# Reordering VectorE's queue in the first attention, and VectorE's and ScalarE's queues around the second block's output projection

**Profile.** How to read it: one execution, slowest core, us unless ns; L and a number is a source line. 1 busy time by engine, 2 the same in 40 slices (tenths; PEclk the granted TensorE clock), 3 DMA queues, 4 the chain that set the end, 5 groups by cost and what they waited for, 6 DMA issues and landing times.

```text
span 1776.9 us, 27509 instructions
## 1 busy us (share of the span) xinstructions
PE 1703.4 (96%) x11564; PEld 1500.6 (84%) x11564; DVE 1172.0 (66%) x1288; ACT 939.5 (53%) x1057; POOL 225.3 (13%) x209
## 2 busy tenths in 40 slices
PE   6999998999899999899989999999999999999999
PEld 3887886888589787688879989899999999989998
DVE  2547668899865766889987576564446756655443
ACT  5435545877544455588764463454436555445342
POOL 0420020000025002001006302000001700210000
PEclk9999998999889999899999999999999999999999
DMA  9975586999845237599947435556645634536551
GB/s 362 347 261 190 207 316 239 368 375 373 295 152 190 72 120 264 204 375 376 355 156 251 141 119 182 165 175 213 212 168 179 212 120 143 181 128 214 190 189 72
DMA packets 207305, 393.28 MB, mean 221 GB/s; under 512 B 6128, under 2 KB 143344, under 8 KB 191312
## 3 DMA queue, kind: packets, MB, share of 16 engines
q1 hardware_dynamic: 204768, 381.71, 62.1%
q0 software_dynamic: 1712, 7.50, 1.1%
q10 hardware_dynamic: 704, 2.33, 0.4%
HBM read 390.46 MB, written 1.05 MB: 220 GB/s over the span
## 4 chain that ended last, share of the span: by engine, by line
PE 77%; DVE 9%; ACT 4%; issue 4%; POOL 4%; DMA 1%; SPq 0%; POOLq 0%; DVEq 0%; ACTq 0%
PE ps L570 22%; PE ps L571 21%; PE ps L572 21%; DVE low L1950 3%; PE ps L668 2%; ACT whi L1357 2%; POOL TB L2838 1%; DMA AR<-in_w_ada 1%; PE ps L873 1%; PE ps L687 1%; PE ps L841 1%; DVE small L2013 1%; PE ps L856 1%; PE ps L588 1%; PE ps L1007 1%
## 5 line engine op out<-in xcount | busy, mean ns | idle before, releaser
L1950 DVE TENSOR_TENSOR low<-raw,whi 128x2048 fp32r<-128x2048 f32 x310 | 715.1, 2316 | 377.2 <-ACT whi L1357 375.6
L1357 ACT ACTIVATE whi<-raw 128x2048 fp32r<-128x2048 f32 x310 | 591.2, 1913 | 321.9 <-PE ps L572 289.0
L570 PE MATMUL ps<-Hh,whi 128*128 128x256 f32 x1536 | 438.5, 285 | 0.0
L571 PE MATMUL ps<-Hl,whi 128*128 128x256 f32 x1536 | 434.4, 283 | 0.0
L572 PE MATMUL ps<-Hh,low 128*128 128x256 f32 x1536 | 434.4, 283 | 0.0
L570 PE MATMUL ps<-whi,Hh 128*128 128x256 f32 (+1 forms) x896 | 291.2, 325 | 21.0 <-DVE low L1950 7.8
L570 PEld LDWEIGHTS ps<-Hh,whi 128*128 128x128 f32 x1536 | 294.3, 192 | 14.1 <-issue 13.6
L571 PEld LDWEIGHTS ps<-Hl,whi 128*128 128x128 f32 x1536 | 294.5, 192 | 0.5
L572 PEld LDWEIGHTS ps<-Hh,low 128*128 128x128 f32 x1536 | 294.4, 192 | 0.0
L571 PE MATMUL ps<-low,Hh 128*128 128x256 f32 (+1 forms) x896 | 286.6, 320 | 0.0
L572 PE MATMUL ps<-whi,Hl 128*128 128x256 f32 (+1 forms) x896 | 286.4, 320 | 0.0
(11 more groups left out here) (327 smaller groups left out, 2159.6 us busy)
## 6 DMA issues: line engine op xcount, KB each, us to landing
raw<-in_w_gu SPq DMA_DIRECT2D x80, 1024.0 KB, 5.1
raw<-in_w_ff SPq DMA_DIRECT2D x66, 1024.0 KB, 5.0
raw<-in_w_in SPq DMA_DIRECT2D x58, 1024.0 KB, 6.0
raw<-in_w_d SPq DMA_DIRECT2D x40, 1024.0 KB, 5.0
raw<-in_w_gate SPq DMA_DIRECT2D x32, 1024.0 KB, 5.4
ada<-in_w_ada SPq DMA_DIRECT2D x16, 1024.0 KB, 6.9
raw<-in_w_out SPq DMA_DIRECT2D x16, 1024.0 KB, 5.0
AR<-in_w_ada SPq DMA_DIRECT2D x13, 1024.0 KB, 8.8
```

What stands on the lines that cost most here:

```text
L570: pe.matmul(out, lhs[0], rhs[0], start=start, stop=False)
L571: pe.matmul(out, lhs[0], rhs[1], start=False, stop=False)
L1357: act.activation(wide(i, whi), wide(i, raw), ACT.Copy).then_inc(*up("w_hi", i))
L1950: dve.tensor_tensor(wide(i, low), wide(i, raw), wide(i, whi).bitcast(F32), ALU.subtract).then_inc(*up("w_lo", i))
```

**Timings so far.**

| what | value |
|---|---|
| median of 3 runs | 1776.78 us (1776.42 to 1778.45) |
| profiled execution | 1778.69 us, span 1776.9 us |
| mean granted TensorE clock | 0.982 |
| PE busy | 1703.4 us (96%) |
| VectorE (DVE) busy | 1172.0 us (66%) |
| ScalarE (ACT) busy | 939.5 us (53%) |
| mean DMA rate | 221 GB/s |

**Reference program.**

```python
def first_block(x, ...):
    for l in range(DEPTH):                       # DEPTH = 2
        h = _layer_norm(x) * (1.0 + sc1) + sh1
        mix = _mixer(h, w_in[l], ...)            # both attentions, gates, w_pa, w_pb, w_o
        x = _layer_norm(DN_ALPHA * x + g1 * mix, ln1_g[l], ln1_b[l])
        ...                                      # mixture of experts
def _mixer(h, ...):
    proj = h @ w_in                              # q, k, v of both attentions, and 2048 columns of gates
    out_a = _global_gqa(qa, ka, va)              # 8 heads, softmax over 256 keys
    ...                                          # 4 heads, each with 3 groups of 256 keys and one softmax
    merged = g_a * (out_a @ w_pa) + g_b * (out_b @ w_pb)
    return merged @ w_o

def hybrid_layer(x, mem, ...):                   # second block, two layers
    ...
    x = x + merged @ w_out
    a, g = jnp.split(rms_norm(x, norm_ffn_g) @ w_ffn_in, 2, axis=-1)
    return x + (jax.nn.silu(a) * g) @ w_ffn_out
```

**Change tried.** VectorE's queue in the first block's attention: `scored(1)` moves ahead of `next_gate(0)`; the copies `turned(0, 0)` and `turned(0, 1)` move ahead of `divided(1)` and `gate(1)`; `turned(2, 0)` and `turned(2, 1)` move ahead of `divided(3)` and `gate(3)`. In the second block ScalarE makes the high half of the unit four places after `out 1` ahead of its part of the lift of tile 0, not behind it, and VectorE does `add("out", 1)` between the low halves behind `out 1` and `out 2`. TensorE's, GpSimd's and the DMA queue's programs are as before. Both layers of both blocks run this code.

```diff
@@ program_act, second_block
                 taken("B", l, "out", 0)
+                taken("B", l, "out", 1)
                 lift(sid, g, None, 0)
-                taken("B", l, "out", 1)
                 taken("B", l, "out", 2)
                 taken("B", l, "out", 3)
@@ program_dve, first_block
                 scored(0)
                 divided(0)
                 gate(0)
+                scored(1)
                 next_gate(0)
-                scored(1)
+                turned(0, 0)
+                turned(0, 1)
                 divided(1)
                 gate(1)
-                for g in range(3):
-                    turned(0, g)
+                turned(0, 2)
                 turned(1, 0)
...
                 gate(2)
                 divided(2)
                 scored(3)
+                turned(2, 0)
+                turned(2, 1)
                 divided(3)
                 gate(3)
-                for g in range(3):
-                    turned(2, g)
+                turned(2, 2)
                 turned(3, 0)
@@ program_dve, second_block
                 taken("B", l, "out", 1)
+                add("out", 1, out_of)
                 taken("B", l, "out", 2)
-                add("out", 1, out_of)
                 taken("B", l, "out", 3)
```

**Predicted.** TensorE, 96% busy, was taken to bound the kernel, so its standing around the moved work counts. Terms -5.7 - 0.8 + 3.9 - 4.2 = -6.8 us gave 1770.0 us, within 1766 to 1775.

**Outcome.** About level: a run takes 0.4% less time than it did.

The changed kernel takes 1770.24 us (median of 5 runs, 1767.05 to 1772.21), the kernel before in the same rounds 1777.3 us (1776.42 to 1778.83). The ratio is 0.996 with a 95% interval of 0.9947 to 0.9973: 7.1 us less, and clear of no change.

The account below looks back on a forecast made before the run.

Parts of the forecast that it names:

- Layer 1 of the attention, forecast -5.7 and -0.8 us: First attention, layer 1: first pair loses 3.31 us stall and half-speed stretch, saving 5.7; third pair loses a 0.8 us wait.
- a new wait for the division: Layer 1's attention, first pair: TensorE newly waits some 0.3 us for division, already counted in the 5.7 us saved.
- Layer 0, forecast +3.9 us: First attention, layer 0: transpositions wait for banks VectorE empties later, losing 1.8 us at first pair, 2.1 at third.
- a little to win: First attention, layer 0: called "little to win", TensorE's old wait of 0.47 us.
- The second block, forecast -4.2 us: Second block: TensorE's waits for normalised rows and a low half go, saving 2.1 us per layer, 4.2 together.
- Both waits should go: Second block: TensorE's 1.55 us wait for normalised rows and 0.7 us wait for a low half both vanish.
- The way to no gain: Layer 0's two new stalls, about 2 us each, bring half clock, some 3 us each; time stays at 1776 us.

**Why the prediction was right, and where its terms were off.**

**The main cause.** The kernel fell from 1777.3 to 1770.24 us because TensorE no longer stands idle in layer 1 of the first attention. Before, it waited 3.31 us for VectorE's copy of the first turned probabilities, which stood behind a low half (VectorE's 2.3 us subtraction that makes the low part of a float32 weight), the second pair's maxima, its division and a gate's copy. It then ran at half the clock (granted 0.50, 1.2 GHz) until about 602.4 us. With the new order in layer 1 alone, and nothing else changed, the kernel took 1769.29 us against 1776.58 us, ratio 0.9957 (0.9943 to 0.9971), which is as much as the whole change gave. The other two parts roughly cancel: alone, layer 0's new order took 2.5 us more and the second block's two moves 1.6 us less than the kernel before, by the medians. The forecast was 1770.0 us with 1766 to 1775.

The terms below are also measured by offsets: how much earlier or later the same instruction starts in the profile of the changed kernel than in that of the kernel before, at the two ends of a stretch.

**Layer 1 of the attention, forecast -5.7 and -0.8 us.** The forecast was that both the stall and the half clock behind it go at the first pair of heads, and a wait of 0.8 us at the third. That is what came. The offsets show -6.0 us at the first pair and -0.8 us at the third. The 0.3 us by which a new wait for the division was to spoil the first did not show: TensorE's matmuls wait for nothing there. With only the maxima moved ahead, the stall was 1.70 us, the granted clock stayed at 1.00, and 4.3 us of the 6.0 were already won: 1.6 us of shorter stall and 2.7 us of speed. So the two causes were priced rightly, about 3.3 us of standing and 2.7 us of half speed. The price of half speed is not fixed, though: in the profile of the kernel with layer 0 alone reordered, where layer 1 still waited 3.29 us, the pair took 1.1 us less than in the kernel before, as the half clock ended one group of eight matmuls sooner. The Trainium skill, "TensorE: Matmul & The Clock Gate", Part 1, says that a hardware monitor sets the array's clock by how busy it has lately been, and that it has just the two states 1.2 and 2.4 GHz; the trace agrees as to the two states, 0.50 behind the stall before and 1.00 without it, but idle time in the profile does not tell when they change, as the last section shows.

**Layer 0, forecast +3.9 us.** The forecast was a loss, because TensorE would wait for PSUM banks (the eight buffers it writes into) that VectorE now empties later. The mechanism was right, the size too large. The ring of banks gives the third part's transposition the banks of the gate and of the modulation sum; with these emptied after the copies and the division, TensorE stands 1.75 us in each of two pairs. With the gates' copies ahead of the probabilities' copies, and all else as in the change, both waits were gone. The term measures +3.1 us (1.3 and 1.8) by the offsets, and the new order in layer 0 alone gave 1779.3 against 1776.83 us, 2.5 us more (ratio 1.0011, 1.0001 to 1.002). It was mis-sized mostly at the first pair, 1.8 us put and 1.3 measured: there the old wait of 0.47 us, called a little to win, was left out of the sum. At the third pair 2.1 us were put and 1.8 measured.

**The second block, forecast -4.2 us.** This term was the most mis-sized: 2.1 us per layer were forecast, 1.4 measured. The forecast was that two waits of TensorE go, one for a low half and one for the normalised rows behind the addition. "Both waits should go" was wrong for the second. The wait for normalised rows shrank from 1.55 to 0.76 us only. The addition came 2.2 us earlier, but its move also put two low halves of VectorE back to back over GpSimd's part of the normalisation, whose last operation then took 2.49 us in place of 0.56. It also pushed the next low half back, so that one of TensorE's products came 0.3 us late. With the addition put back behind the low half and ScalarE's earlier high half kept, GpSimd's operation took 0.56 us again, and TensorE began to turn the normalised rows only 0.3 us later. So nearly all of this gain, 1.1 of 1.4 us, comes from ScalarE's earlier high half, and not from the addition that the prediction put first. In total time the two moves alone gave 1775.24 against 1776.83 us, ratio 0.9996 (0.9985 to 1.0006), which is not clear of nothing; in that kernel's one profile the 1.4 us of each layer lasted to the end.

**The sum.** The forecast was -6.8 us, the moved stretches measure -6.5, the medians differ by 7.1. Two errors, 0.8 us too much loss in layer 0 and 1.4 us too much gain in the second block, had opposite signs; that the total came out to a quarter of a microsecond is luck beside a spread of 5 us between executions.

**The way to no gain.** The prediction's strongest way to no gain was that layer 0's new stalls of about 2 us would bring the half clock at about 3 us each. In the profile of the whole change they did not. In that of the kernel with layer 0 alone reordered the first did: eight transpositions took 1.93 us at a granted clock of 0.53, and the second, equally long, did not. So the risk was real, but smaller: by the offsets that pair of heads lost 3.0 us and not 1.3, which is 1.7 us and not 3 for the half clock.

**What stays open.** The kernel with the gates' copies first, in which both waits of layer 0 are gone, took 1768.93 us, 1.3 us under the change, where the trace has 3.5 us less of standing. The interval of its ratio, 0.9936 to 0.9969, holds both numbers. A kernel with the new order in layer 1 only and the second block's two moves was not run; by the offsets it would save 6.8 + 2.8 = 9.6 us, an estimate.

**What to carry to other kernels.**

Price a stall of the busiest engine by what follows it as well: here 3.3 us of waiting cost 6.0 in all, and shortening it to 1.7 us was enough to keep the clock in that run. When a copy is moved ahead in an engine's queue, walk the ring of buffers and ask which later step needs a bank that something now behind it must empty; putting those cheap emptyings (0.68 and 0.15 us) first removed the new waits of 1.75 us. When a code path is unrolled per layer, read each layer's trace: the same order was worth -6.8 us in one layer and +3.1 us in the other.

**What the runs showed of the hardware.**

A stall of TensorE of 1.75 us was followed by the full clock in five places of three profiles and by half the clock (1.93 us for eight transpositions that else take 1.09) in one; after 3.29 to 3.31 us it was half in all three profiles that have such a stall. The clock also fell where TensorE had no idle time by the profile: in 440 to 450 us of the kernel before it was busy 10.00 of 10 us and the granted clock was 0.83, in the changed kernel 1.00. Just before it fell, TensorE ran sixteen small matmuls (8 rows by 128 columns, 2.05 us), the same in both kernels, and then full-size ones. Differences in code that the change left alone made 5 us between the two profiles, over two thirds of what the change is worth, so single executions can't rank orders that differ by a few microseconds.

A one-column GpSimd operation took 0.56 us alone and 2.49 us when it began during the second of two low halves that VectorE made back to back, in both layers; it ended 0.4 us after that low half. The operation ahead of it, one column too, was held already in the kernel before. In the second block's layer 0, tile 0 and then tile 1, with VectorE's low half behind them:

```profile
1144.94 0.19 POOL L2706 TENSOR_SCALAR small<-small 128x1 f32<-128x1 f32 x1 [11.37 <-ACT T L1382]
...
1163.00 0.98 POOL L2706 TENSOR_SCALAR small<-small 128x1 f32<-128x1 f32 x1 [17.22 <-ACT T L1382]
1164.06 0.56 POOL L2707 TENSOR_TENSOR small<-small,mhalf 128x1 f32<-128x1 f32 x1
...
1161.64 2.29 DVE L1950 TENSOR_TENSOR low<-raw,whi 128x2048 fp32r<-128x2048 f32 x1
```

With no low half running it took 0.19 us. Begun within one, it took 0.98 us and ended at 1163.98, 0.05 us after the low half (1161.64 + 2.29 = 1163.93). So 0.8 us of this chain, which TensorE waits for, was lost in the kernel before and still is in the changed one. The Trainium skill, "SBUF — State Buffer", section "SBUF: two separate sides", states that a VectorE operation with two SBUF inputs and a GpSimd operation that reads SBUF share one pair of ports under an exclusive lock held for the whole instruction. The trace agrees: both short operations ended just after VectorE's subtraction (0.05 and 0.4 us), whenever they had begun, and were not just slower in proportion.
